# Query copies, one-hot builds and dot groups in another order in a hybrid encoder layer with product-key experts

**Profiler page.** The page is one execution under the profiler, slowest core; times in us unless marked ns, Lnnn a source line. Parts: engine busy times, 40 slices in busy tenths (PEclk is TensorE's granted clock), DMA queues, the critical chain, the costliest instruction groups (busy, mean ns, idle before and its releaser), DMA issues.

```text
span 2290.7 us, 18609 instructions
## 1 busy us (share of the span) xinstructions
PE 1815.9 (79%) x5999; PEld 1257.8 (55%) x5999; DVE 1586.2 (69%) x3419; ACT 458.3 (20%) x1089; POOL 963.1 (42%) x787
## 2 busy tenths in 40 slices
PE   5969872978778686646235999999985699999999
PEld 2445730446657344434234666666664566666666
DVE  0562879965776754455888997787859976666665
ACT  1231010122222214454435000000026610000000
POOL 0000035733544552322565566555543264454442
PEclk9968985967776898777567999999998899999999
DMA  4503457996866594533576999999993489999998
GB/s 154 184 0 132 144 182 254 349 304 185 263 214 219 181 381 158 177 128 116 165 264 229 395 392 409 409 409 409 401 374 120 138 335 409 409 410 409 409 409 334
DMA packets 234729, 628.03 MB, mean 274 GB/s; under 512 B 62911, under 2 KB 75475, under 8 KB 234624
## 3 DMA queue, kind: packets, MB, share of 16 engines
q0 software_dynamic: 110592, 402.70, 47.4%
q1 hardware_dynamic: 118248, 216.79, 25.9%
q10 hardware_dynamic: 5792, 7.34, 0.9%
HBM read 613.85 MB, written 13.14 MB: 274 GB/s over the span
## 4 chain that ended last, share of the span: by engine, by line
PE 49%; DVE 9%; ACT 4%; POOL 2%; issue 1%; DMA 1%; ACTq 0%; SPq 0%; PEldq 0%; DVEq 0%
PE ps L1288 39%; PE ps L1234 4%; PE ps L1274 3%; DVE rows L1990 3%; PE ps L1214 2%; POOL rows L980 2%; ACT arena L1630 1%; ACT arena L1618 1%; DVE arena L2021 1%; DVE arena L2027 1%; DVE arena L2040 1%; ACT arena L1621 1%; DVE h_rows L2021 1%; PE ps L1247 1%; DVE arena L2025 0%
## 5 line engine op out<-in xcount | busy, mean ns | idle before, releaser
L980 POOL DMA_INDIRECT rows<-in_peer_u_dram,idx x640 | 829.6, 1296 | 1143.7 <-DVE dots L1990 688.2
L1288 PE MATMUL ps<-arena 128*128 128x512 f32 x2048 | 883.2, 594 | 10.3 <-DMA arena<-in_peer_v_dram 7.7
L1990 DVE CUSTOM_DVE_ANT_0 rows<-rows,h_rows 128x1024 f32<-128x1024 f32 x640 | 760.6, 1222 | 179.8 <-DMA rows<-in_peer_u_dram,idx 175.1
L1288 PEld LDWEIGHTS ps<-arena 128*128 128x128 f32 x2048 | 605.0, 295 | 287.5 <-issue 12.5
L1274 PE MATMUL ps<-arena 128*128 128x128 f32 x768 | 146.3, 355 | 174.9 <-ACT arena L1630 168.7
L1274 PEld LDWEIGHTS ps<-arena 128*128 128x128 f32 x768 | 129.8, 257 | 189.3 <-issue 184.7
L2040 DVE SCALAR_TENSOR_TENSOR arena<-rows,dots,arena 128x1024 f32<-128x1024 f32 x128 | 164.4, 1285 | 85.9 <-DMA rows<-in_peer_v_dram,idx 85.1
L980 POOL DMA_INDIRECT rows<-in_peer_v_dram,idx x128 | 129.4, 1011 | 156.2 <-DVE arena L2040 136.9
L1044 PE MATMUL ps<-arena 128*128 128x512 f32 x400 | 180.6, 611 | 13.8 <-DVE gates L1974 12.5
L1234 PE MATMUL ps<-arena 128*128 128x256 f32 (+1 forms) x512 | 159.8, 470 | 2.3 <-ACT arena L1516 2.3
L1044 PEld LDWEIGHTS ps<-arena 128*128 128x128 f32 x400 | 77.7, 197 | 108.0 <-issue 93.5
(11 more groups left out here) (191 smaller groups left out, 1485.8 us busy)
## 6 DMA issues: line engine op xcount, KB each, us to landing
arena<-in_peer_v_dram SPq DMA_DIRECT2D x256, 512.0 KB, 6.8
arena<-in_w_in_dram SPq DMA_DIRECT2D x10, 2048.0 KB, 10.1
arena<-in_peer_wq_dram SPq DMA_DIRECT2D x8, 2048.0 KB, 10.5
rows<-in_peer_u_dram,idx POOLq DMA_INDIRECT x640, 9.0
arena<-in_w_out_dram SPq DMA_DIRECT2D x4, 2048.0 KB, 9.5
arena<-in_cache_k_dram SPq DMA_DIRECT2D x64, 128.0 KB, 6.9
arena<-in_cache_v_dram SPq DMA_DIRECT2D x32, 256.0 KB, 5.2
arena<-in_x_prompt_dram SPq DMA_DIRECT2D x8, 512.0 KB, 6.6
```

The costliest lines, as they stand in the source:

```text
L980: nc.gpsimd.indirect_dma_start(rows[:, (row + k) % SLOTS, :], None, table[0], bass.IndirectOffsetOnAxis(ap=idx[:, n * GRP + k:n * GRP + k ...
L1288: ins = pe.matmul(bank(2 * s + half), coefs[:, s, :, i], vring[:, n % VRING, 512 * half:512 * (half + 1)], start=(i == 0), stop=False, ski ...
L1990: v.tensor_tensor_reduce(rows[:, r % SLOTS, :], rows[:, r % SLOTS, :], h_rows[:, e % 2, :], 1.0, 0.0, ALU.mult, ALU.add, dots[:, n * GRP + ...
```

**Starting point.**

| | us |
|---|---|
| median of 3 runs | 2289.74 (2285.05 to 2290.74) |
| profiled execution, its own time | 2292.47 |
| its span in the trace | 2290.7 |
| TensorE matmul busy | 1815.9 (79%) |
| VectorE busy | 1586.2 (69%) |
| GpSimd busy | 963.1 (42%) |
| ScalarE busy | 458.3 (20%) |
| the two table passes in the chain (L1288) | 441.70 and 441.54 |

**Reference program.**

```python
qh = (xb @ peer_wq).reshape(T, PEER_HEADS, 2, PEER_HALF)
s = einsum('thcd,ckd->thck', qh, peer_keys)      # scores; top 16 of each half, then top 16 of 256 pairs
...
g = softmax(top_s)
u = take(peer_u, eidx)                           # 128 rows of 1024 for each token
act = gelu(einsum('thk,td->thk', u, xb))         # the dots
coef = g * act
out = einsum('thk,thkd->td', coef, take(peer_v, eidx))
```

**Modification.** The item `make` is split into `makex` (ScalarE) and `makey` (VectorE). Around each query or pick step, the scaling of the last step's quads and the x of this step's now stand ahead of the step's own item; y and the last step's quads, and their copy out, stand behind it. `COST["proj"]` is halved. The 64 dot groups of e = 0 and 1 are spread up to the pick step before the last two, not up to the picks' end. The six dot groups of e = 2 that stood between the picks and the build of e = 1 are gone from there: that build carries 14 dot groups in place of 8. The build of e = 2 and 3 keeps 4, at the same places. The coefficients of e = 1 are made right ahead of their build.

```diff
-BUILD_SHARE = (4, 16)
+BUILD_GROUPS = (14, 4)
-LAG = 1
-COST = {"norm": 4, "proj": 7, "att": 8, "attsum": 5, "ln": 14, "outhalf": 8, "out": 9, "query": 6.5,
+COST = {"norm": 4, "proj": 3.5, "att": 8, "attsum": 5, "ln": 14, "outhalf": 8, "out": 9, "query": 6.5,
         "pickstep": 4.5, "pick": 4.5}
...
-            if g == 1 and e:
+            if g == 1 and e > 2:
                 out.append(("coef", e - 1))
+            if e == 1 and g == 1:
+                out.append(("coef", 0))
...
-    early = 2 * NGRP + 6
-    out = items[:second] + spread(items[second:mid], every[:2 * NGRP]) + items[mid:] + groups(every[2 * NGRP:early])
+    done = items.index(("pickstep", 1, PASSES[1][0], 1, PICK_STEPS - 2))
+    early = 2 * NGRP
+    out = items[:second] + spread(items[second:done], every[:early]) + items[done:]
...
+        if i in places:
+            upto = QUADS * (places.index(i) + 1) // len(places)
+            step = [("quad", 0, q) for q in range(built, upto)]
+            pending = steps[-1] if steps else []
+            free = max(0, XQ - len(pending))
+            mixed += [("scale",) + q[1:] for q in pending]
+            mixed += [("makex",) + q[1:] for q in step[:free]]
+            mixed.append(it)
+            mixed += [("makey",) + q[1:] for q in step[:free]]
+            mixed += pending
+            mixed += [("take",) + q[1:] for q in pending]
+            for q in step[free:]:
+                mixed += [("makex",) + q[1:], ("makey",) + q[1:]]
+            built = upto
+            steps.append(step)
+            continue
         mixed.append(it)
...
-        if i in places:
-            upto = QUADS * (places.index(i) + 1) // len(places)
-            steps.append([("quad", 0, q) for q in range(built, upto)])
-            built = upto
-            n = len(steps) - 1
-            mixed += [("make",) + q[1:] for q in steps[n]]
-            mixed += [("scale",) + q[1:] for q in steps[n - LAG]] if n >= LAG else []
-            mixed += steps[n - LAG] if n >= LAG else []
-            mixed += [("take",) + q[1:] for q in steps[n - LAG]] if n >= LAG else []
...
-        for e in DENSE[G][1 - G:]:
-            for q in range(QUADS):
-                out.append(("quad", e, q))
-                if (e % 2 * QUADS + q) % BUILD_SHARE[G] == BUILD_SHARE[G] - 1:
-                    take(1)
+        todo = [("quad", e, q) for e in DENSE[G][1 - G:] for q in range(QUADS)]
+        for k, it in enumerate(todo):
+            out.append(it)
+            take(BUILD_GROUPS[G] * (k + 1) // len(todo) - BUILD_GROUPS[G] * k // len(todo))
```

More of the change, by code:

```diff
@@ L194, in plan @@
             mixed += [("split", 0), ("turnpicks", 0)]
-        if i in places:
-            upto = QUADS * (places.index(i) + 1) // len(places)
-            steps.append([("quad", 0, q) for q in range(built, upto)])
-            built = upto
-            n = len(steps) - 1
-            mixed += [("make",) + q[1:] for q in steps[n]]
-            mixed += [("scale",) + q[1:] for q in steps[n - LAG]] if n >= LAG else []
-            mixed += steps[n - LAG] if n >= LAG else []
-            mixed += [("take",) + q[1:] for q in steps[n - LAG]] if n >= LAG else []
-    for step in steps[-LAG:]:
+    for step in steps[-1:]:
         mixed += [(kind,) + q[1:] for kind in ("scale", "quad", "take") for q in step]
@@ L1702, in _ @@
                     build_copy(it)
-                elif kind == "make":
+                elif kind == "makex":
                     x_quad(("quad",) + it[1:])
@@ L2088, in _ @@
                     late_top(it)
-                elif kind == "make" or (kind == "quad" and it[1]):
+                elif kind == "makey" or (kind == "quad" and it[1]):
                     make_quad(("quad",) + it[1:])
```

**Effect.** Change in run time: -4.0%.

| | before | after |
|---|---|---|
| median, us | 2290.24 (4 runs, 2285.05 to 2293.45) | 2199.58 (4 runs, 2195.56 to 2201.41) |
| profiled execution, its own time, us | 2292.47 | 2201.41 |
| its span, us | 2290.7 | 2199.7 |

The ratio is 0.9604, with a 95% interval of 0.9581 to 0.9626: about 91 us less.

A forecast was written before the change was run, and what follows sets the result against it. The prediction took the query stage to be bound by a round trip between ScalarE's scaling and TensorE, not by any engine. It summed 2290 - 47 (query stage) - 14 (picks and build) = 2229 us, range 2196 to 2264.

The forecast's parts named there:

- the size of the query stage: Query stage: with scaling and x ahead of the query copy, it falls from 207 us to 160, 47 less.
- The floor: Query stage: it can fall towards TensorE's own busy time of 122.6 us.
- The crowding: Second half of the query stage: VectorE's pick steps and dots crowd it and VectorE ends last; stage at 160 us.
- Dots between quads after the picks: After the picks and in the following build: gathers' start hides behind the build; 141 us become about 127, 14 less.
- Dots moved out of the projections: About five groups leave the projections, some four enter attention and output; these 20 to 25 us of work cancel.
- The table passes: The two table passes keep their work, so the gain made earlier lasts to the end.
- The way to slower: Attention and queries: VectorE's in-order dots already set the pace; four more groups add 20 us, about 2308; slower: 0.07.

**Why the prediction was right in its mechanism and too small in its main term.**

**What caused the gain.** The query stage runs from the transposes that open the build of e = 0 to the last score, 857.8 to 1084.3 us before. In it, ScalarE's program held the scaling of a quad's y behind the query copy, the copy of scores and the making of x; TensorE, in order, stood before the quad (the product of four tokens' x and y) until the scaling was done, in nearly every step. Moved ahead of the query copy, the scaling runs under the next query's matmuls. With that reorder alone, and every dot left at its old place, the kernel took 2199.87 us, against 2199.58 for the whole change and about 2290 before. With everything but the reorder it took 2292.28. So the reorder is the main cause, shown from both sides; with the scaling alone moved, it took 2206.35. TensorE's wait for the scaling fell from 82.7 to 18.4 us in the stage, and VectorE's wait for scores from 108.4 to 13.3. The 117.2 us of waits that the prediction counted up to 1200 us also hold those of the last picks and of the build of e = 1.

**The step that failed: the size of the query stage.** The prediction put the stretch from the first build step to the last score at 160 us, down from 207. That stretch takes 121 us after the change (884.2 to 1005.4): 86 us less, not 47, and by the whole stage 91.4 less. The 160 stood for 122.6 us of TensorE's work and 37 on top of it. Measured after the change, the work is 101.7 us and the idle time 19.5. So 21 of the 39 us missed are the floor, and 18 are the crowding.

- *The floor.* The prediction took TensorE's busy time before, 122.6 us, as a floor. That time was recorded at a mean granted clock of 0.77, between the two levels of 1.2 and 2.4 GHz, because TensorE had stood idle in each step and the quad behind a wait ran slow: 2.05 us often, against 1.06 without a wait. With most of the waits gone the clock is 0.92 and the stage's same 509 matmul records fall from 137.9 to 115.5 us. The Trainium skill's page "TensorE: Matmul & The Clock Gate" says in its part on the HAM clock gate that the clock follows how busy TensorE has been of late; the trace agrees, with 0.78 before and 0.92 after. The run that kept the old order and filled TensorE's wait with unused products confirms that the clock is a term of its own: the granted clock rose to 0.94, queries and quads took 15.2 us less, and the stage was 15.6 us shorter though each quad came as late behind its scores (2274.42 us in all).
- *The crowding.* The prediction expected VectorE's pick steps and dots to end last in the second half. The place was right, the size was not. Up to 926 us TensorE now works without a pause, at a granted clock of 1.00. In the 80.4 us from there to the stage's end VectorE is busy 75.9 us, and TensorE's whole 18.4 us of waits for the scaling lie there; the scaling in turn waits 12.8 us for VectorE's y. The dots that the change added to the stage did not make it longer by much: with the reorder alone VectorE had 108.9 us of work there instead of 119.8, and the stage took 134.2 us instead of 135.1.

In sum, of the 91.4 us, 22.4 are TensorE's work at a higher clock and 69.0 are idle time, most of it the 64.3 us less wait for the scaling.

**Dots between quads after the picks: close to the forecast.** The prediction gave 14 us for spreading the six dot groups over the build instead of waiting for their gathers. From the last score to the first chunk the time fell from 173.9 to 159.3 us, 14.6 less, and VectorE's waits for gathers in that stretch, 13.9 us before, are gone. The size is less sure than the match suggests: with the old places of the dots the stretch took 170.4 to 174.4 us in four profiles, and with the new ones 159.3, and 164.0 in the run without the reorder.

**Dots moved out of the projections: did not cancel.** The prediction let what the projections gain cancel against what attention and output lose. With the dots, VectorE's busy time fell from 184.3 to 168.4 us in the projections and rose from 205.7 to 219.7 in attention. The projections became 4 us shorter; attention became 7.5 longer and the end of the convolution with the output projection 10 longer. The queries began at 871.3 us instead of 857.8. The size is uncertain: with the old places of the dots the start lay between 853.4 and 865.1 in four profiles, with the new ones at 866.1 and 871.3. Means of 858.7 and 868.7 put the loss at about 10 us. It is about what the build gains, which fits that everything but the reorder came to no difference (ratio 1.0008, 0.9990 to 1.0026).

**Luck in the total.** The time of 2199.58 us lies inside the stated range of 2196 to 2264, 3.6 us from its fast end. The query stage's miss alone would have carried it past that end; the 13.5 us that the profile shows lost ahead of the queries, which the prediction had at nothing, brought it back.

**The table passes.** They kept their work, and the time from the first chunk on stayed within 1.5 us (1032.5 and 1034.0), so all that was gained earlier lasted to the end.

**The way to slower** (dots already set the pace of attention and of the queries, and the round trip only changes its name) did not happen in the queries, where 10.9 us more of VectorE's work went with 0.9 us more of stage. Its sum was also off by 2 us: 2290 and 20 make 2310, not 2308.

Why four to five moved groups cost more in attention and output than they saved in the projections was not tried by itself; in the output stage VectorE worked through 24 dots ahead of its first addition instead of 20, and waited for gathers between them.

**What to carry to other kernels.**

In a pipeline over in-order engines, look at what stands between an operand's inputs being ready and the instruction that makes it: an item that belongs to the last step should be queued ahead of the one that waits for this step's matmuls. Moving one such item, 32 quads' scaling, was worth about 84 us of 2290.

When a wait of TensorE is to be removed, do not take its busy time beside that wait as the floor. Take the same instructions from a stretch without waits, and read the granted clock of both.

Moving work away from one crowded stage is a gain only as far as the next stage has room; here the profiles show 4 us gained in one and 17.5 lost in the two behind it (some 10 us net as a mean over six profiles).

**What the runs showed of the hardware.**

Unused products on TensorE can shorten a stage that waits for another engine: 14 of them ahead of the first quad of each step of the query stage raised the granted clock of that stage from 0.78 to 0.94 and made the kernel 0.8% faster (ratio 0.9920), though they put 59.2 us more work on TensorE. The traces do not show how few would do.
